# Four places instead of two for gathered rows in the expert loop of an encoder layer, and gathers issued six blocks ahead instead of four

**Profiler page.** The page is one execution under the profiler, slowest core; times in us unless marked ns, Lnnn a source line. Parts: engine busy times, 40 slices in busy tenths (PEclk is TensorE's granted clock), DMA queues, the critical chain, the costliest instruction groups (busy, mean ns, idle before and its releaser), DMA issues.

```text
span 1832.1 us, 19350 instructions
## 1 busy us (share of the span) xinstructions
PE 1663.0 (91%) x7383; PEld 1085.2 (59%) x7383; DVE 803.3 (44%) x1325; ACT 419.7 (23%) x740; POOL 248.6 (14%) x354
## 2 busy tenths in 40 slices
PE   6998979999999999899898899999989989992997
PEld 5765844444556776545544566666656666662664
DVE  6569495666542112111297322223222222226785
ACT  3111152333331101011201122112212212222433
POOL 0000010000000000000000122222222222225540
PEclk9989578999999999999898999999999999995999
DMA  5692000000020110222341797998987888867881
GB/s 228 263 399 96 1 0 1 1 0 32 0 109 32 39 56 32 84 100 88 128 186 58 286 353 286 325 340 289 340 334 285 325 339 307 300 234 280 281 288 46
DMA packets 74777, 328.35 MB, mean 179 GB/s; under 512 B 13568, under 2 KB 15936, under 8 KB 64064
## 3 DMA queue, kind: packets, MB, share of 16 engines
q1 hardware_dynamic: 31344, 180.32, 26.6%
q0 software_dynamic: 35136, 113.28, 17.0%
q10 hardware_dynamic: 8208, 33.55, 4.6%
HBM read 244.24 MB, written 96.47 MB: 186 GB/s over the span
## 4 chain that ended last, share of the span: by engine, by line
PE 57%; DMA 16%; issue 15%; DVE 9%; POOL 2%; ACT 0%; SPq 0%; POOLq 0%; DVEq 0%
DMA xg<-hn_rows,idx 12%; PE psum L1850 9%; PE psum L1751 6%; PE psum L1676 6%; PE psum L1868 5%; PE psum L1714 5%; PE psum L1730 3%; PE psum L1728 3%; PE psum L1729 3%; PE psum L1837 3%; PE psum L1662 2%; PE psum L1692 2%; PE psum L1693 2%; PE psum L1788 2%; DMA y_rows<-lp 1%
## 5 line engine op out<-in xcount | busy, mean ns | idle before, releaser
L1850 PE MATMUL psum<-wexp,xgT 128*128 128x256 f32 (+1 forms) x2176 | 316.2, 381 | 0.0
L1850 PEld LDWEIGHTS psum<-wexp,xgT 128*128 128x128 f32 (+1 forms) x2176 | 250.6, 153 | 81.6 <-issue 34.5
L1868 PE MATMUL psum<-wexp,lp 128*128 128x512 f32 (+1 forms) x544 | 175.5, 624 | 0.0
L531 ACT ACTIVATE lp<-psum 128x512 f32<-128x512 f32 (+1 forms) x176 | 77.1, 438 | 397.7 <-PE psum L1850 272.0
L1837 PE MATMUL psum<-const,xg 128*128 128x128 f32 x720 | 97.6, 280 | 47.7 <-DMA xg<-hn_rows,idx 45.3
L1676 PE MATMUL psum<-pexp,vaug 128*128 128x512 f32 x256 | 132.2, 598 | 0.0
L1837 PEld LDWEIGHTS psum<-const,xg 128*128 128x128 f32 x720 | 82.4, 144 | 68.4 <-DMA xg<-hn_rows,idx 55.3
L1751 PE MATMUL psum<-wout,mergedT 128*128 128x512 f32 x256 | 114.4, 607 | 5.2 <-DMA wout<-in_w_out 5.2
L531 ACT ACTIVATE pexp<-psum 128x512 f32<-128x512 f32 x128 | 76.4, 597 | 157.5 <-PE psum L1693 157.5
L805 DVE TENSOR_TENSOR sg<-sg,psum 128x512 f32<-128x512 f32 x32 | 20.6, 684 | 201.5 <-ACT sg L531 201.5
L1412 DVE COPY lp<-psum 128x128 f32<-128x128 f32 x88 | 25.7, 292 | 186.6 <-PE psum L1856 186.6
(11 more groups left out here) (284 smaller groups left out, 2506.4 us busy)
## 6 DMA issues: line engine op xcount, KB each, us to landing
wexp<-in_w_exp SPq DMA_DIRECT2D x72, 1536.0 KB, 9.7
y_rows<-lp POOLq DMA_DIRECT2D x88, 512.0 KB, 9.6
y_rows<-const ACTq DMA_DIRECT2D x1, 32768.0 KB, 89.2
wm<-in_w_merge SPq DMA_DIRECT2D x8, 1408.0 KB, 6.0
htile<-in_x SPq DMA_DIRECT2D x8, 512.0 KB, 3.6
h_rows<-htile SPq DMA_DIRECT2D x8, 512.0 KB, 2.6
hn_rows<-hntile SPq DMA_DIRECT2D x8, 512.0 KB, 2.6
late<-in_w_ple_gate SPq DMA_DIRECT2D x16, 256.0 KB, 5.7
```

Source lines behind the costliest of these rows:

```text
L531: return nc.scalar.activation(out_, in_, func, **kw)
L1850: ins = mm(psum[own_rows, 2 + b, 0:2 * F], xgT[:, b, c, own_rows], wexp[:, slot, 2 * F * c:2 * F * c + 2 * F], start=(c == 0), stop=(c == ...
L1868: ins = mm(psum[own_rows, 4 + 2 * b + nh, :], hidT[:, b, own_rows], wexp[:, slot, at:at + HALF], start=True, stop=True)
```

**Starting point.**

| | us |
|---|---|
| median of three timed runs | 1822.92 (1822.66 to 1831.28) |
| the profiled execution's own time | 1833.79 |
| its span, first to last instruction | 1832.1 |
| PE busy | 1663.0 (91%) |
| DVE busy | 803.3 (44%) |
| ACT busy | 419.7 (23%) |
| GpSimd busy | 248.6 (14%) |
| mean granted TensorE clock of full speed | 0.942 |

**Computes.**

```python
def moe(xn, w_router, router_bias, w_exp_gate, w_exp_up, w_exp_down, ...):
    scores = jax.nn.sigmoid(jnp.dot(xf, w_router))
    ...                       # top 8 of 64 experts per token, from 4 of 8 groups; gates = their weights
    def expert_step(acc, ew):
        wg, wu, wd, g = ew    # (1024, 128), (1024, 128), (128, 1024), (tokens,)
        hid = jax.nn.silu(xf @ wg) * (xf @ wu)
        return acc + (hid * g[:, None]) @ wd, None
    routed, _ = lax.scan(expert_step, jnp.zeros_like(xf), (w_exp_gate, w_exp_up, w_exp_down, gates))
    shared = (jax.nn.silu(xf @ w_sh_gate) * (xf @ w_sh_up)) @ w_sh_down
    return (routed + shared).reshape(B, L, D)
```

**Change tried.**

`xg2` holds two further places, and `xgs` lists all four; block t uses place t % 4. GpSimd gathers blocks 0 and 1 as before. Then it waits for DVE's copy of the first turned block (`xd`), sets `xg2` to zero, and gathers blocks 2 and 3 into it; blocks 4 and 5 follow into places 0 and 1, which blocks 0 and 1 have left. In the loop the wait is the old one (`xt_ready` of block t+2), and what it releases is the gather of block t+6 instead of t+4. Each place has its own semaphore, and PE's `turn_x` waits for that of its place. Transposes, copies, products, stores and weight loads are the same.

```diff
-AHEAD = 4
+AHEAD = 6
...
+        xg2 = sb("xg2", [P, 2, D])
+        xgs = [xg[:, 0, :], xg[:, 1, :], xg2[:, 0, :], xg2[:, 1, :]]
...
-                pool_.indirect_dma_start(xg[:, b, :], None, hn_rows, bass.IndirectOffsetOnAxis(idx[:, b:b + 1], 0),
+                pool_.indirect_dma_start(xgs[b], None, hn_rows, bass.IndirectOffsetOnAxis(idx[:, b:b + 1], 0),
...
-            for t in range(4):
-                if t >= 2:
-                    pool_.wait_ge(S("xt_ready"), t - 1)
-                gather(t, t % 2)
+            gather(0, 0)
+            gather(1, 1)
+            pool_.wait_ge(S("xd"), 1)
+            nc.gpsimd.memset(xg2[:], 0.0).then_inc(S("tile_set"), 1)
+            pool_.wait_ge(S("tile_set"), 7)
+            for t in range(2, AHEAD):
+                if t >= 4:
+                    pool_.wait_ge(S("xt_ready"), t - 3)
+                gather(t, t % 4)
             for t in range(MAIN):
                 pool_.wait_ge(S("xt_ready"), t + 3)
-                gather(t + 4, t % 2)
+                gather(t + AHEAD, (t + AHEAD) % 4)
                 store_y(t, t % 2)
...
-                    gather(t + 4, k % 2)
+                    gather(t + AHEAD, (k + AHEAD) % 4)
                     store_y(t, k % 2)
...
+            for k in range(4):
+                pool_.wait_ge(S(f"gathered{k}"), 4 * steps + (32 if k < 2 else 16))
             for k in range(2):
-                pool_.wait_ge(S(f"gathered{k}"), 8 * steps + 32)
...
-            def turn_x(t, b, count, early=False):
-                pe.wait_ge(S(f"gathered{b}"), 16 * count + 16)
+            def turn_x(t, b, g, count, early=False):
+                pe.wait_ge(S(f"gathered{g}"), 16 * count + 16)
...
-                    turn_x(t + 2 + k, k, t // 2 + 1)
+                    turn_x(t + 2 + k, k, (t + 2 + k) % 4, (t + 2 + k) // 4)
...
-                        turn_x(t + 2 + k, k, LOOP // 2 * m + (MAIN + n + 2) // 2)
+                        turn_x(t + 2 + k, k, (n + 2 + k) % 4, m + (MAIN + n + 2 + k) // 4)
```

More of the change, by code:

```diff
@@ L1836, in turn_x @@
                 for c in range(NC):
-                    ins = tr(psum[:, c // 4, P * (c % 4):P * (c % 4) + P], xg[:, b, P * c:P * c + P], ident)
+                    ins = tr(psum[:, c // 4, P * (c % 4):P * (c % 4) + P], xgs[g][:, P * c:P * c + P], ident)
                 ins.then_inc(S("xt_ready"), 1)
@@ L1878, in weights_of @@
                 return [e % RING for e in experts]
-            turn_x(0, 0, 0, True)
-            turn_x(1, 1, 0)
+            turn_x(0, 0, 0, 0, True)
+            turn_x(1, 1, 1, 0)
             for t in range(0, MAIN, 2):
```

**Forecast.** TensorE, 91% busy, bounded the kernel, losing time to late gathers and the slow clock after them. 56.2 us gained, less 4.5 (start) and 4 (next late transfers), made 47.7; 1822.9 less 47.7 gave 1775 us, range 1765 to 1812.

**After the run.** New time over old: 0.9729, so faster.

The changed kernel took 1778.63 us in the median of four runs (1777.93 to 1778.88), the kernel before 1827.1 us beside it (1822.66 to 1835.55). The ratio is 0.9729, with a 95% interval of 0.9687 to 0.977. The profiled execution took 1778.42 us against 1833.79 before: 55.4 us less. That is more than the medians differ by (48.5), since the profiled execution of before was one of the slower ones.

What follows compares the result with a forecast made beforehand.

Steps and rivals of the forecast that it cites:

- The floor of the loop: Expert loop without any wait: 28 plain pairs of 12.41 us and 16 team pairs of 12.83, 552.8 us.
- part 1: Expert loop: gathers six blocks ahead end all gather waits and slow clock behind the first pair, 56.2 us gained.
- Part 2, the start: Loop's first pair: gathers 2 and 3 go out later, behind a copy and memset; 4.5 us lost, bounds 2.5 to 8.
- 22 to 24 named as a sign: Sign that the prediction is right: the loop's first pair takes 22 to 24 us.
- Part 3, what is late next: Expert loop: same bytes in less time, so gathers, weights or stores might become late; 4 us lost.
- limit for a lasting landing: Stores in the expert loop: a lasting landing up to 11.0 us fits a 12.41 us pair.
- rival A: Expert loop: late stores take the place of late gathers, 37 us given back, 1812 us; chance 0.16.
- The base: Median of the timed runs of the kernel before, 1822.9 us, from which the gain was subtracted.
- sum of 47.7 us: Whole kernel: net gain forecast, 56.2 less 4.5 for the start and 4 for what is late next.
- B: Expert loop: transfers set its length, DMA share stays at 0.86, nothing is won, 1823 us; chance 0.07.
- C: Expert loop: the store's circle outgrows the old pair of 13.98 us, 23 us slower, 1846 us; chance 0.07.
- D: Expert loop: GpSimd's order, not the place, holds gathers back; 1.2 us, counted within the forecast, no separate chance.

Runs made afterwards that it cites:

- places_only: The changed kernel with its four places, but each turn again releases the gather four blocks ahead instead of six; 1835.7 us, 1.0023 of the kernel before.
- before_light: The kernel before, with two thirds of each expert load left out from expert 8 on; 1784.7 us, 0.9736 of the kernel before.
- early_zero: The changed kernel, with new places zeroed and gathers 2 and 3 issued once the table of rows is ready; 1774.2 us, 0.9676 of the kernel before.
- after_heavy: The changed kernel with 256 KB more loaded behind each of the 56 main-part expert loads; 1780.9 us, 0.9711 of the kernel before.
- after_heavier: The changed kernel with 512 KB more loaded behind each of the 56 main-part expert loads; 1802.7 us, 0.9823 of the kernel before.
- after_again: The changed kernel unaltered, timed once more in a later group; 1780.8 us, 0.9707 of the kernel before.

**Why the prediction was right, and where not.**

The forecast was 1775 us and the measured median 1778.6. The mechanism was right. The number is closer than its terms deserve, as two of them erred one way and the base the other: that part is luck.

- **The floor of the loop and part 1: right.** 56.2 us of excess behind the first pair were to go. All 43 later pairs run at 12.31 to 12.83 us; measured that way the term is 57.4 us, as the first pair took 19.90 us and the rest 539.25, against 596.67 before. That the slow clock would go with the idle time held. Behind the first pair PE was busy 555.57 us before (first line) and 539.25 now (second line), 16.3 less for the same work:

```profile
1049.46:1646.13 596.67, 555.57 (x3455) 388.01 (x3454) 161.74 (x344) 126.67 (x258) 154.10 (x258) 0.98 0.86 312
```

```profile
1050.07:1589.32 539.25, 539.25 (x3455) 383.93 (x3454) 160.66 (x344) 124.15 (x258) 154.42 (x258) 1.00 0.92 345
```

  places_only shows that the lead did it, before_light that it was the expert loads that made the old lead too short. The floor of 552.8 us was right to 1.2 us: early_zero's loop, without any wait, takes 551.6.
- **Part 2, the start: mis-sized.** Taken as 4.5 us, with a lower bound of 2.5; it cost 1.4 (19.90 against 18.47 us), and the first pair took 19.9 us, not the 22 to 24 named as a sign. The steps up to the issue were right to 0.7 us, as the changed kernel's timeline shows; the flight was not.

```profile
1029.18 1.81 POOL L506 MEMSET xg<- 128x2048 f32 x1 [11.85 <-DVE xgT L1407]
...
1032.09 1.01 POOL L480 DMA_INDIRECT xg<-hn_rows,idx  x1 [0.85 <-POOL idx L476]
...
1042.44 1.97 PE L1845 MATMUL psum<-const,xg 128*128 128x128 f32 x8 [5.08 <-DMA xg<-hn_rows,idx]
...
1047.42 1.09 PE L1845 MATMUL psum<-const,xg 128*128 128x128 f32 x8 [0.62 <-DMA xg<-hn_rows,idx]
```

  The memset took 1.81 us. The gather went out 1.8 us later by the clock, 2.6 counted from the loop's begin, and reached the turn after 10.35 us, not 14.4 and not the 11.5 of before. That even the lower bound failed is my error: it held the flight fixed at least at the old length. The other traces agree: with the new start (six more kernels) this flight takes 10.4 to 11.0 us and the first pair 20.3 to 20.7; with the old one (before_light) 11.8 and 18.7. So the later start costs 1.2 to 2.2 us, never 2.5. Gathers 4 and 5, issued early, have no part in it, as places_only has the new start without them. A reading that fits, but was not tested, is that the crowd of the loop's start has partly drained by the time the later gather needs it.
- **Part 3, what is late next: mis-sized.** Taken as 4 us, it was nothing: PE waited for no store and no weights behind the first pair, at the very end neither. In the loop itself the share rose to 0.92, not to 0.95. The bytes are the same (346 GB/s over 559.15 us), but by shares of two decimals the DMA engines were busy for some 514 us with them and not for 529 as before, which scaling the share had assumed; why, I did not test:

```profile
1030.17:1589.32 559.15, 553.45 (x3514) 394.43 (x3513) 164.40 (x352) 127.09 (x264) 162.02 (x271) 1.00 0.92 346
```

  Stores landed in 10.6 us, just inside the 11.0 I had put as the limit for a lasting landing, so the change itself didn't try that limit. after_heavy did: the median over its loaded stretch is 12.0 us, and PE had no gap. A median above the limit is not yet a lasting landing, as short landings (4.5 us at least) stand between the long ones. The place where a late store bites was named wrong too: it isn't the next copy into `xgT` that gate/up wants, but `hidden`, and PE waits at the turn of hidden.
- **The rule of the skill.** The Trainium skill's page "DMA: Bandwidth & Descriptors", section "Where 436 GB/s comes from", puts the HBM side at about 358 GB/s. This case's traces don't agree: in after_heavy 379 GB/s ran for 514 us without holding PE, and in after_heavier, at 390, the stores held it. The measurement decides: what that rule added to rival A's chance was not earned.
- **The base: too low.** The sum of 47.7 us was 7.7 short of the profiled executions' 55.4. I subtracted it from a median of three runs, 1822.9; with a fourth that median is 1827.1, and it is 1830.8 and 1835.0 in the two later groups. The short sum and the low base cancelled to within 4 us. The gain itself, as a difference of medians, was 48.5 us here and 54.2 between after_again and the kernel before beside it.
- **Rivals.** A, B and C did not come about; after_heavier shows that A is real and how much more traffic it takes. D (GpSimd's order holds the gathers) is answered by the changed kernel itself, which has the same order and no late gather behind the first pair, and by before_light.

**What to carry to other kernels.**

A transfer that is late by a little, every second time, costs more than its waits: here 45 us of idle brought 17 us of low clock. Compare the room from issue to need with the longest landing, not the median, and if the same queue order can release the transfer of a later block, one more block of lead may be all that is needed, as it was here. And when a new buffer has to be cleared first, clear it as soon as its memory is free, not where the code that fills it stands.

**What the runs showed of the hardware that I had not expected.**

With 14.7 MB more in the same loop, the sixteen DMA engines moved 379 GB/s at a share of 0.97, mixed from expert loads, gathered rows and stores, and behind the first pair PE waited for no transfer. With 29.4 MB more they moved 390 GB/s at the same share, and PE waited 18.1 us behind late stores. Neither the share nor the median landing of the stores tells the one from the other.
